# Moving one semaphore wait of each instruction from a standing instruction into the instruction itself, in a hybrid decoder layer on eight cores

### Which function is being tuned?

```python
D_MODEL, BATCH, SEQ, DEC_BATCH, DEC_SEQ = 1024, 8, 2048, 128, 8
def trunk_layer(x, c, pool_buf, hgrn_s, ...):
    sh1, sc1, g1, sh2, sc2, g2 = split(silu(c) @ w_ada + b_ada)
    z = (x * (1 + sc1) + sh1) @ w_in        # pool | q | f | i | out_gate | gate_A | gate_B
    y_pool, new_buf = pool_mixer(z_pool, pool_buf, ...)
    y_hgrn, new_s = hgrn2_mixer(z_q, z_f, z_i, z_og, hgrn_s, ...)  # S_t = diag(f_t) S_{t-1} + (1-f_t) i_t^T
    merged = sigmoid(z_ga) * (y_pool @ w_a) + sigmoid(z_gb) * (y_hgrn @ w_b)
    x = layer_norm(ALPHA * x + g1 * (merged @ w_out))
    h = x * (1 + sc2) + sh2
    ffn = (silu(h @ w_gate) * (h @ w_up)) @ w_down
    return layer_norm(ALPHA * x + g2 * ffn), new_buf, new_s
```

### What does the change do?

For each operation the outstanding waits are gathered first, one for each semaphore, with the highest value. One of them, a wait on an engine's semaphore, is attached to the operation's own instruction with `wait_op`; the wait on the engine's own semaphore is preferred, otherwise the first that may ride does, and all others still stand in front. Waits on DMA semaphores always stand. On TensorE only waits that protect a tile about to be overwritten may ride; a wait for data that the matmul reads (weights or moving data) still stands in front.

```diff
     def _collect(self, eng, r, w):
         deps = {}
+        must = self.must = set()
...
                 if o2.eng == eng and eng == "pe":
                     return
+                if raw:
+                    must.add(id(o2))
                 deps[id(o2)] = ref
...
         o.deps = self._collect(eng, r, w)
+        o.ride = set(id(d[1]) for d in o.deps if d[0] == "e" and (eng != "pe" or id(d[1]) not in self.must))
...
             for o in ops[name]:
+                need = {}
                 for d in o.deps:
                     if d[0] == "e":
                         sem, val, key = esem[d[1].eng], d[1].val, d[1].eng
+                        free = bool(o.ride) and id(d[1]) in o.ride
                     else:
                         sem, val, key = d[1].dsem, d[2], id(d[1])
+                        free = False
                     if seen.get(key, 0) >= val:
                         continue
-                    e.wait_ge(sem, val)
+                    if key in need:
+                        p = need[key]
+                        if val > p[1]:
+                            need[key] = (sem, val, free and p[2])
+                        else:
+                            need[key] = (sem, p[1], free and p[2])
+                    else:
+                        need[key] = (sem, val, free)
+                late = None
+                for key, (sem, val, free) in need.items():
                     seen[key] = val
+                    if free and o.fn is not None and (late is None or key == name):
+                        if late is not None:
+                            e.wait_ge(late[0], late[1])
+                        late = (sem, val)
+                    else:
+                        e.wait_ge(sem, val)
                 if o.fn is None:
                     continue
                 ins = o.fn(e)
+                if late is not None:
+                    ins.wait_op(late[0], late[1], "sem-ge")
```

More of the change, by code:

```diff
@@ L36 @@
 class Op:
-    __slots__ = ("eng", "fn", "deps", "inc", "val", "dtok", "dval")
+    __slots__ = ("eng", "fn", "deps", "inc", "val", "dtok", "dval", "ride")
     def __init__(self, eng, fn):
@@ L46, in __init__ @@
         self.dval = 0
+        self.ride = None
 class Trk:
```

### What did one profiled run look like?

How to read it: one execution, slowest core, us unless ns; L and a number is a source line. 1 busy time by engine, 2 the same in 40 slices (tenths; PEclk the granted TensorE clock), 3 DMA queues, 4 the chain that set the end, 5 groups by cost and what they waited for, 6 DMA issues and landing times.

```text
span 2650.5 us, 30702 instructions; the slowest of 8 cores (2613.4 to 2650.5 us)
## 1 busy us (share of the span) xinstructions
PE 1397.1 (53%) x9240; PEld 801.1 (30%) x9240; DVE 1039.1 (39%) x2327; ACT 708.0 (27%) x1276; POOL 178.6 (7%) x165
## 2 busy tenths in 40 slices
PE   1354443377379724444448649763334332581993
PEld 0232222144145412222225326432122221240551
DVE  1344543312422154445442442234555562225225
ACT  3333334333344222333221121012232221112101
POOL 0000100011000000001101000000111110010000
PEclk9676665688689866666669969886566555796996
DMA  7322023556268712000001403313211313331331
GB/s 228 131 96 69 28 80 137 169 178 213 97 201 284 246 45 75 32 33 32 1 32 64 143 17 111 95 33 111 68 60 64 96 33 40 68 124 40 112 104 40
DMA packets 102544, 253.70 MB, mean 96 GB/s; under 512 B 24176, under 2 KB 46960, under 8 KB 92144
## 3 DMA queue, kind: packets, MB, share of 16 engines
q1 hardware_dynamic: 102384, 251.75, 29.8%
HBM read 197.20 MB, written 54.52 MB: 95 GB/s over the span
## 4 chain that ended last, share of the span: by engine, by line
PE 41%; DVE 20%; issue 14%; DMA 13%; ACT 8%; POOL 2%; DVEq 1%; SPq 1%; ACTq 0%; POOLq 0%
PE PS L369 41%; DVE arena L357 11%; ACT arena L364 7%; DVE arena L360 4%; DMA arena<-wada 3%; DMA arena<-xT 2%; DVE arena L354 2%; DMA arena<-win 2%; DMA arena<-wd 2%; POOL arena L357 2%; DMA arena<-wscr 1%; DMA zps<-arena 1%; ACT arena L366 1%; DVEq L150 1%; DVE arena L352 1%
## 5 line engine op out<-in xcount | busy, mean ns | idle before, releaser
L369 PE MATMUL PS<-arena 128*128 128x512 bf16 (+5 forms) x9104 | 1379.4, 311 | 1225.7 <-ACT arena L364 423.8
L369 PEld LDWEIGHTS PS<-arena 128*128 128x128 bf16 x9104 | 789.4, 105 | 1814.1 <-issue 1437.5
L364 ACT ACTIVATE arena<-PS 128x512 f32<-128x512 f32 (+8 forms) x588 | 266.2, 471 | 1151.9 <-PE PS L369 815.8
L364 ACT ACTIVATE arena<-arena 128x128 bf16<-128x128 f32 (+8 forms) x527 | 355.7, 701 | 610.3 <-DVE arena L360 170.6
L357 DVE TENSOR_TENSOR arena<-arena 128x4 f32<-128x4 f32 (+15 forms) x713 | 340.7, 487 | 71.7 <-ACT arena L364 25.3
L357 POOL TENSOR_TENSOR arena<-arena 128x512 bf16<-128x512 f32 (+6 forms) x152 | 175.0, 1154 | 1447.3 <-DVE arena L357 961.0
L357 DVE TENSOR_TENSOR arena<-arena,PS 128x512 bf16<-128x512 f32 (+2 forms) x212 | 117.8, 555 | 311.6 <-PE PS L369 221.0
L360 DVE SCALAR_TENSOR_TENSOR arena<-arena,PS 128x128 f32<-128x128 f32 (+2 forms) x352 | 129.3, 396 | 272.2 <-ACT arena L364 203.9
L375 DVE TENSOR_TENSOR_SCAN arena<-arena 128x512 f32<-128x512 f32 (+2 forms) x48 | 41.2, 901 | 307.3 <-ACT arena L364 307.3
L360 DVE SCALAR_TENSOR_TENSOR arena<-PS,arena 128x512 f32<-128x512 f32 x92 | 57.9, 630 | 193.0 <-PE PS L369 165.1
L366 ACT ACTIVATE arena<-arena 128x512 f32<-128x512 f32 (+4 forms) x136 | 89.8, 696 | 119.6 <-DVE arena L354 118.2
(11 more groups left out here) (9 smaller groups left out, 37.9 us busy)
## 6 DMA issues: line engine op xcount, KB each, us to landing
arena<-wscr SPq DMA_DIRECT2D x112, 512.0 KB, 5.0
wscr<-arena SPq DMA_DIRECT2D x56, 512.0 KB, 9.1
arena<-win SPq DMA_DIRECT2D x26, 1024.0 KB, 7.9
arena<-wada SPq DMA_DIRECT2D x24, 1024.0 KB, 6.7
arena<-xT SPq DMA_DIRECT2D x32, 384.0 KB, 5.8
arena<-wg SPq DMA_DIRECT2D x11, 1024.0 KB, 8.5
arena<-wu SPq DMA_DIRECT2D x11, 1024.0 KB, 8.5
arena<-wd SPq DMA_DIRECT2D x16, 704.0 KB, 6.7
```

The lines of the kernel that those rows point to most:

```text
L364: K.op("act", lambda e: e.activation(out=out, in_=in_, func=func, scale=scale), r, w)
L369: K.op("pe", lambda e: e.matmul(out, lhsT=lhsT, rhs=rhs, start=start, stop=stop), r, w)
```

### How fast was the old version?

| | before |
|---|---|
| time, median of 3 runs | 2654.92 us (2644.93 to 2658.43) |
| span of the profiled execution, slowest core | 2650.5 us (cores 2613.4 to 2650.5) |
| instructions in the span | 30702 |
| busy: PE, DVE, ACT, POOL | 1397.1, 1039.1, 708.0, 178.6 us |
| chain that ended last | PE 41%, DVE 20%, issue 14%, DMA 13%, ACT 8% |
| granted TensorE clock, mean | 0.735 of full speed |

### What was expected?

Small operations releasing one another bound the recurrence: 0.8, 0.9 and 0.9 us make 2.6 us per 55 us block, 50 us over 1,050 us; with 8 us for layer norms, discounted to 48 us, forecast 2607 us, range 2555 to 2645 us.

### Did it help?

Faster: a run takes 4.2% less time than it did.

The changed kernel takes 2543.78 us at the median, before 2656.68 us in the same comparison: a ratio of 0.9584 with a 95% interval of 0.9556 to 0.9612, some 110 us less. (Comparisons leave out executions in which one die ran at a lower clock.)

What follows compares the result with a forecast made beforehand.

Steps and rivals of the forecast that it cites:

- The state update: Recurrence steps of 1.19 us: a VectorE wait removed, TensorE's riding; 0.1 us less per step, 0.8 us per 512-column block.
- That the change acts in the recurrence and not in the long projections: Gain expected where small operations release one another; in long TensorE rows a wait satisfied early costs nothing.
- The price of a hop: Reciprocal root: each dependent operation saves 0.04 to 0.05 us, about 0.9 us a block.
- The number of hops: Reciprocal root: some twenty dependent operations a block.
- The number of blocks: Head recurrence: some 1,050 us of blocks of about 55 us each, over three passes.
- The handovers in the rest of a block: Recurrence block outside the root: as many handovers as the root's some twenty operations, another 0.9 us a block.
- The stages behind the recurrence: Layer norms, which use the same chain as the root, may add 8 us.
- The discount: Part stays for release time and overlap with the other head's work: 50 us plus 8 us counted as 48 us.
- The way to the slower side: Carried wait holds up decoding, dependent operations start 0.04 us later, about 40 us cost, 2695 us; slower given 0.08.

### Why the prediction had the sign right and the size wrong

The main cause: on VectorE, an operation that waits for the one before it starts about 0.07 us sooner when it carries the wait itself. In the trace of the kernel before, 921 standing waits for VectorE's own semaphore are carried out only once the VectorE operation ahead has ended, and the operation behind each starts 0.067 us after the wait's start (mean): 62 us in all. In the changed kernel none of this kind is left. With only VectorE's waits for its own semaphore riding, the kernel took 0.9764 of before (0.9737 to 0.979), 63 of the 110 us; with only those of the small reciprocal root riding, 527 of 4180, it took 0.9871 (0.9839 to 0.9903), 34 us. An equal share for each removed wait would have been 14 us there. TensorE's waits alone gave 0.9944 and ScalarE's 0.9948, so 15 and 14 us. All of VectorE's waits together gave 0.9761, 64 us (0.9649 to 0.9874, so 33 to 93 us); the three add up to 93 us. GpSimd's 155 waits, what the parts do together and the intervals' width can all lie in the other 17 us; that wasn't taken apart.

What costs is a standing wait that is carried out while VectorE stands idle, and not every wait instruction. In the kernel before, such a wait takes 0.021 us in the trace, and the operation behind it starts about 0.067 us after the wait began. When waits that had been waited for already were put back in front of VectorE's carrying operations, the root, where they are over while the operation before still runs, kept its pace of 0.47 us for three operations. The state update, where they stand behind another wait with VectorE idle, went back from 1.12 to 1.19 us a step. The whole recurrence kept 70.0 of the 76.2 us. The page "Perfetto Trace Analysis" of the Trainium skill (section "Per-engine timelines") has an instruction for VectorE or ScalarE wait in a queue while the sequencer is already free to decode the next, whereas a sequencer-only instruction holds the sequencer through its wait. By that, the operation behind a standing wait is decoded only after the wait, and the traces agree: 0.07 us a hop.

Point by point:

- **That the change acts in the recurrence and not in the long projections** was right: the recurrence gave 76.2 us of the mean core's 104.0, and the gate and up projections of the first two passes went from 229.5 to 229.2 us.
- **The price of a hop failed.** The forecast priced some twenty dependent operations of the reciprocal root at 0.04 to 0.05 us each, 0.9 us a block or 17 us in all. It took the small "issue" pieces of the chain alone; the standing wait's own 0.02 us, which the chain books under the engine's queue, belongs to the same hop. It also read 0.42 us for two operations as busy time: that line joins two operations of 0.16 us and the hop of 0.10 us between them, and after the change it is 0.35 us long. Measured on the root: 0.62 to 0.47 us for three operations with two such hops. The strings of the root took 155.3 us on the profiled core and 119.7 after the change, 35.6 us less. The number of hops, some twenty, was nearly right: 443 of the 921 above lie in the root, 22 for each of 20 blocks, and at 0.067 us they make 30 of the 35.6 us.
- **The number of blocks was nearly right.** The forecast had 19 (1050 us of 55 us each). The kernel works through 20 (8 of 512 columns, 8 of 256 and 4 of 512 with the samples beside them), 57 us on average (1141.5 / 20).
- **The handovers in the rest of a block were sized too small.** They were put at another 0.9 us a block, 17 us in all, without a row for them. In the recurrence VectorE's waits alone gave 52.8 us and the root's alone 39.2, so VectorE's others some 14; ScalarE's alone gave 10.2. That is 24 us. With TensorE's 10.1 us these parts make 73 of the 76.2 us.
- **The state update was forecast at 0.1 us a step, 15 us in all, part of it on VectorE; it was 0.07, all on TensorE.** With TensorE's waits alone riding, the step fell from 1.19 to 1.12 us, as in the whole change, and the recurrence took 10.1 us less. VectorE's operation there waits for TensorE, for ScalarE and for itself; the wait for itself rides, and in the trace of the changed kernel the other two still stand 0.07 us apart ahead of it. The weights, which were to load ahead, do not: the wait sits on the weight load, which starts at 195.04 us, the matmul at 195.05.
- **The stages behind the recurrence were sized too small.** The layer norms were put at 8 us; they and the down projection gave 20 us. The root over 512 columns went from 8.72 to 8.01 us, and each of the eight steps behind it, in which VectorE and ScalarE hand over to each other, fell by 0.06 to 0.07 us (from 1.57 to 1.50 the first, from 1.62 to 1.56 the others). The pooling and the merge, for which nothing was counted, gave 6 us.
- **The discount** (about 10 us off the 58, for the release itself and for overlap with the other head) went the wrong way: the stages gave 104.0 us on the mean core. What the overlap hides was not measured by itself.
- **The way to the slower side**, a carried wait that holds up decoding, did not occur: no stage became slower.

### What carries over to other kernels?

Let an instruction carry its wait wherever short operations follow one another on one engine, and price the change by the hops that lie open: count the standing waits that are carried out only after the engine's operation before has ended, and take for each the time from the wait's start to the next operation's (here 0.07 us), not the small gap behind the wait alone. A standing wait that is over while the engine still works costs nothing here; one that comes right behind a blocking wait, with the engine idle, costs the 0.07 us even if it was satisfied long before. So neither the number of waits nor that of the removed instructions is a measure. Where an operation has several waits, by this reading the one that comes last is the one worth carrying; here the rule preferred the engine's own, and the state update kept two standing waits (another choice was not tried).

### What did the runs show of the hardware that was not expected?

A wait attached to a matmul shows in the trace on the weight load in front of it: the load started 0.01 us ahead of its matmul (195.04 and 195.05 us), so here a riding wait for a bank does not let the weights go first. And a standing wait on VectorE that was already waited for is hidden or not by where it falls. Of 1997 that were put back, 1471 were carried out while VectorE was at work, and the root kept its pace; the others fell into its idle time, and the step of the state update grew from 1.12 to 1.19 us. Together they left the recurrence within 6.2 us of the changed kernel's 1065.3 us.
